# Ten of eleven FFN down products of the third layer as seven block products each, and three moved instructions

## The chip, the cores and the metric

The kernel is written instruction by instruction for one core of one Trainium2 chip. TensorE (PE) does the matmuls, VectorE (DVE), ScalarE (ACT) and GpSimd (POOL) work on their results, SyncE (SP) issues most of the loads. The metric is the device time of one execution in microseconds (us); the time of before is the median of three runs.

## The reference, cut to what matters

Three layers run one after the other on 256 tokens of width 1024, all in fp32. The third layer is a hybrid of an mLSTM and dilated window attention with eight heads in three groups; it ends in this FFN, whose hidden width is 2816:

```python
    merged = g_a * (y_a @ w_proj_a) + g_b * (y_b @ w_proj_b)
    x = x + merged @ w_out
    hf = rmsnorm(x, norm_ffn_g)
    x = x + (jax.nn.silu(hf @ w_gate) * (hf @ w_up)) @ w_down
    return x
...
    return rmsnorm(x, norm_final_g)
```

## The kernel before, in words

**Three matmuls for one.** Every fp32 operand is split into a high part (ACT copies it to a rounded format, line 1580, `whi`) and a low part (DVE or POOL subtracts the high part from the whole, lines 2139 and 1549, `wlo`). A product is then high x high + high x low + low x high: `three`, lines 555 to 557.

**Weights.** They come in chunks of 1 MB (128 x 2048) in the order of their use. SP loads a chunk into one of two raw buffers as soon as the low part of the chunk two places back is made; ACT writes its high part into one of three split buffers when PE is done with the chunk three places back; DVE makes the low part. Each engine works its queue strictly in the order in which it is written, so these steps stand by hand between the other work.

**The FFN.** Eleven steps of 256 hidden features. In each step PE makes the gate product and the up product (`wide_step`: 48 matmuls of 256 columns each, into banks 4 or 5 and 6 or 7 by turns) and the down product of the step before (`ffn_down`: 2 token blocks x 2 column halves x 2 blocks of 128 hidden features x 3 = 24 matmuls of 512 columns, added up over all steps in banks 0 to 3). DVE scales the gate by the norm (L2781), ACT takes its silu (L2087), DVE multiplies by up (L2787), ACT and DVE split the product (L2091, L2791), and both split the three next weight chunks between these. At the end DVE adds the four banks to the residual (L2152) and ACT, POOL and DVE make the final norm and store it.

**The mixing part of the third layer.** PE takes the chunks qa4, qa5, ka0, then the gates' columns (L1197, it needs an exponential that ACT makes), then for each of four mLSTM heads its matrices, a query chunk (qa0 to qa3) and the head's output (L1221, it needs what DVE makes of ACT's exponentials, L2640), then ka1 to ka5. The mean squares of the heads go to ACT for a root (`C.hms`, `C.hsd`) and back to DVE for a reciprocal (L2658). Later come the values (va0 to va2), the attention's exponentials by pairs of heads (`exponentials`) and the copies of the values out of PSUM (`token_copy`).

Of the kernel before, what the change touches and what calls it, by code (L numbers as in the profile page):

```python
# [23 lines left out]
P = 128  # L24
# [84 lines left out]
def program(nc, t):  # L109
# [8 lines left out]
    with ctx:  # L118
        raw = [sb(f"raw{i}", [P, SLOT]) for i in range(N_RAW)]
# [3 lines left out]
        arena = sb("arena", [P, 20480])  # L123
        xA = sb("xA", [P, 2, KT, SEQ], F32R)
        with nc.sbuf_tensor("xB", [P, 2, KT, SEQ], F32R) as xB, nc.sbuf_tensor("xC", [P, 3072], F32R) as xC:
            pass
        landing = sb("landing", [P, 7168])
        raw_bufs = [raw[0][:, :], raw[1][:, :]] + [landing[:, SLOT * i:SLOT * i + SLOT] for i in range(3)]
# [13 lines left out]
        st = sb("st", [P, 496])  # L142
        psum = ctx.enter_context(nc.psum_tensor("psum", [P, 8, 512], F32))
# [15 lines left out]
        late_junk = area(7168, 512)  # L159
# [15 lines left out]
        def add(name, loads, n, lo="pool"):  # L175

            chunks.append({"name": name, "loads": loads, "n": n, "lo": lo})
            return len(chunks) - 1
# [10 lines left out]
        def rows(name, w, k0, k, n, lo="pool"):  # L189
            add(name, [(0, k, n, 0, n, w[:, k0:k0 + k, :])], k * n, lo)  # L190
# [82 lines left out]
        for x, (kind, j) in enumerate(seq):  # L273
            lo = "pool" if x < 2 else "dve"
            if kind == "d":
                rows(f"ffn.d{j}", wd, 2 * j, 2, D, lo=lo)
            else:
                cols(f"ffn.{kind}{j}", wg if kind == "g" else wu, STEP * j, STEP, lo=lo)
# [4 lines left out]
        raw_sem = [sem(f"weights_landed{i}") for i in range(N_RAW + 3)]  # L283
        hi_sem = sem("weight_high_ready")
        lo_sem = {"pool": sem("weight_low_ready_pool"), "dve": sem("weight_low_ready_dve")}
        landed, count = [0] * NC, [0] * (N_RAW + 3)
        first_raws = (0, 1, 2, 3, 4, 0, 1, 2, 3, 4, 2)
        raw_of, prev_raw, last_raw = [0] * NC, [None] * NC, {}
        low, low_n = [0] * NC, {"pool": 0, "dve": 0}
        for c in range(NC):  # L290
            raw_of[c] = first_raws[c] if c < len(first_raws) else c % N_RAW
            prev_raw[c] = last_raw.get(raw_of[c])
            last_raw[raw_of[c]] = c
            count[raw_of[c]] += 16 * len(chunks[c]["loads"])
            landed[c] = count[raw_of[c]]
            low_n[chunks[c]["lo"]] += 1
            low[c] = low_n[chunks[c]["lo"]]
# [128 lines left out]
        prod_done, fhi_done, flo_done = sem("ffn_product_done"), sem("ffn_high_done"), sem("ffn_low_done")  # L426
        fdown_done = sem("ffn_down_done")
# [32 lines left out]
        silu_buf, prod_buf = area(4096, 2, 512), area(5120, 512)  # L460
        gate_buf, rs_row = area(5632, 2, 512), area(6656, SEQ)
        fin_g = area(8192, D)
        fin = area(10240, NB, D)

# [11 lines left out]
        late_scale = st[:, 282:284]  # L476
# [57 lines left out]
        def _(pe):  # L534
# [15 lines left out]
            def slot(c, k, n):  # L550
                v = [w[c % N_SPLIT][:, 0:k * n].rearrange("p (k n) -> p k n", n=n) for w in (whi, wlo)]
# [153 lines left out]

            def mlp(i):
# [145 lines left out]
            for part in range(2):  # L852
                if part:
                    pe.wait_ge(hi_sem, c + 1)
# [474 lines left out]
            names = [f"F.res{q}" for q in range(4)]  # L1329

            def wide_step(c, lo_count, free_count, b, tiles=None):
                pe.wait_ge(lo_sem[chunks[c]["lo"]], lo_count)
                if free_count is not None:
                    pe.wait_ge(prod_done, free_count)
# [7 lines left out]
            def ffn_down(c, lo_count, h_count, j2, start, last):  # L1342
                pe.wait_ge(lo_sem[chunks[c]["lo"]], lo_count)
                pe.wait_ge(flo_done, h_count)
                hb = xC[:, 1024 * j2:1024 * j2 + 1024].rearrange("p (s k n) -> p s k n", s=2, k=2)
                ins = down_products(c, lambda k, blk: hb[:, 0, k, blk * P:blk * P + P],
# [1488 lines left out]
```

## Time and profile before

| what | us |
|---|---|
| median of three runs | 1135.98 |
| lowest and highest run | 1134.36, 1136.65 |
| the profiled execution, its own time | 1137.27 |
| its span on the core | 1135.5 |

The span is what the profile covers, from the first to the last instruction; the execution's time has 1.8 us more around it. Times of the rows below count from the span's start. A view by time lists start, duration, engine, line, operation, output and inputs, and in brackets how long the engine had been idle and what ended that. PE's matmuls overlap, so the pace is read from their starts.

### The profile page before, as it was taken

How to read it: one execution, taken by the hardware profiler on the slowest of the kernel's cores; microseconds unless marked ns; L12 is line 12 of the kernel's file. 1: busy time of each engine (PE TensorE's matmuls, PEld its weight loads, DVE VectorE, ACT ScalarE, POOL GpSimd, SP SyncE). 2: the span in 40 equal slices, each digit the busy share in tenths (PEclk: the TensorE clock that was granted, in tenths of full speed). 3: DMA queues.
4: the chain of work that ended last, by engine and by line, in shares of the span. 5: the costliest groups of instructions: out<-in, count | busy, mean ns of one | idle time of the engine just before them, and what ended most of it. 6: DMA issues, size and time to landing. Idle time of an engine off the chain costs nothing.

```text
span 1135.5 us, 17776 instructions
## 1 busy us (share of the span) xinstructions
PE 1108.9 (98%) x7033; PEld 984.0 (87%) x7033; DVE 710.8 (63%) x998; ACT 584.0 (51%) x767; POOL 138.2 (12%) x104
## 2 busy tenths in 40 slices
PE   8999999999989999999999999999999999999997
PEld 7767888888878888888888999898899989999996
DVE  5865666656668656665556978466587565554554
ACT  5574644444679554444455546455555346443443
POOL 3542200000275340000030000000000011000001
PEclk8999999999999999999999999999999999999999
DMA  9735465555343246655544655436653544656552
GB/s 319 257 114 112 148 222 187 185 185 185 117 140 110 75 129 228 197 188 185 185 169 166 222 154 161 133 121 227 196 163 118 185 148 151 221 186 198 188 170 89
DMA packets 138782, 193.96 MB, mean 171 GB/s; under 512 B 7147, under 2 KB 112840, under 8 KB 138716
## 3 DMA queue, kind: packets, MB, share of 16 engines
q1 hardware_dynamic: 126796, 181.92, 48.7%
q10 hardware_dynamic: 11312, 11.05, 3.6%
q8 instruction: 45, 0.74, 0.3%
q0 software_dynamic: 608, 0.08, 0.1%
q14 instruction: 21, 0.17, 0.0%
HBM read 191.90 MB, written 6.37 MB: 175 GB/s over the span
## 4 chain that ended last, share of the span: by engine, by line
PE 79%; DVE 7%; ACT 6%; DMA 4%; issue 3%; ACTq 0%; POOL 0%; DVEq 0%; POOLq 0%
PE psum L555 20%; PE psum L556 19%; PE psum L557 19%; PE psum L722 9%; PE psum L723 5%; ACT arena L1566 3%; PE psum L643 2%; DMA skew_a<-tab_a 2%; ACT whi L1580 2%; DVE wlo L2139 2%; DVE psum L2517 1%; PE psum L1279 1%; DVE arena L2345 1%; PE psum L1252 1%; DMA raw<-in_a_w_in 1%
## 5 line engine op out<-in xcount | busy, mean ns | idle before, releaser
L2139 DVE TENSOR_TENSOR wlo<-raw,whi 128x2048 fp32r<-128x2048 f32 (+3 forms) x147 | 332.8, 2267 | 186.4 <-ACT whi L1580 185.5
L1580 ACT ACTIVATE whi<-raw 128x2048 fp32r<-128x2048 f32 (+3 forms) x167 | 312.2, 1872 | 247.6 <-PE psum L557 159.0
L555 PE MATMUL psum<-xA,whi 128*128 128x256 f32 x840 | 239.4, 285 | 2.7 <-DVE wlo L2139 1.7
L556 PE MATMUL psum<-xA,whi 128*128 128x256 f32 x840 | 237.6, 283 | 0.0
L557 PE MATMUL psum<-xA,wlo 128*128 128x256 f32 x840 | 237.6, 283 | 0.0
L1549 POOL TENSOR_TENSOR wlo<-raw,whi 128x288 fp32r<-128x288 f32 (+3 forms) x51 | 89.9, 1789 | 762.5 <-ACT whi L1580 762.3
L722 PE MATMUL psum<-xA,whi 128*128 128x512 f32 x512 | 181.9, 398 | 0.0
L555 PEld LDWEIGHTS psum<-xA,whi 128*128 128x128 f32 x840 | 160.3, 191 | 5.8 <-DVE wlo L2139 3.3
L556 PEld LDWEIGHTS psum<-xA,whi 128*128 128x128 f32 x840 | 160.4, 191 | 0.7
L557 PEld LDWEIGHTS psum<-xA,wlo 128*128 128x128 f32 x840 | 160.4, 191 | 0.1
L555 PE MATMUL psum<-whi,xC 128*128 128x512 f32 (+1 forms) x384 | 149.2, 388 | 1.5 <-DVE xC L2457 1.1
L556 PE MATMUL psum<-wlo,xC 128*128 128x512 f32 (+1 forms) x384 | 148.6, 387 | 0.0
L557 PE MATMUL psum<-whi,xC 128*128 128x512 f32 (+1 forms) x384 | 148.2, 386 | 0.0
L723 PE MATMUL psum<-xA,wlo 128*128 128x256 f32 x512 | 143.7, 281 | 0.0
L722 PEld LDWEIGHTS psum<-xA,whi 128*128 128x128 f32 x512 | 96.2, 188 | 23.2
L555 PE MATMUL psum<-whi,xA 128*128 128x512 f32 (+1 forms) x256 | 100.0, 391 | 0.4 <-POOL wlo L1549 0.4
L557 PE MATMUL psum<-whi,xA 128*128 128x512 f32 (+1 forms) x256 | 98.3, 384 | 0.0
L556 PE MATMUL psum<-wlo,xA 128*128 128x512 f32 (+1 forms) x256 | 98.2, 384 | 0.0
L723 PEld LDWEIGHTS psum<-xA,wlo 128*128 128x128 f32 x512 | 96.7, 189 | 1.2
L555 PEld LDWEIGHTS psum<-whi,xC 128*128 128x128 f32 x384 | 72.1, 188 | 16.9 <-issue 1.2
L557 PEld LDWEIGHTS psum<-whi,xC 128*128 128x128 f32 x384 | 72.1, 188 | 14.4
L556 PEld LDWEIGHTS psum<-wlo,xC 128*128 128x128 f32 x384 | 72.1, 188 | 12.5
(272 smaller groups left out, 1379.0 us busy)
## 6 DMA issues: line engine op xcount, KB each, us to landing
raw<-in_w_in SPq DMA_DIRECT2D x42, 1024.0 KB, 5.0
raw<-in_mlp_w_up SPq DMA_DIRECT2D x32, 1024.0 KB, 5.5
raw<-in_mlp_w_down SPq DMA_DIRECT2D x32, 1024.0 KB, 4.9
raw<-in_w_gate SPq DMA_DIRECT2D x11, 1024.0 KB, 5.1
raw<-in_w_up SPq DMA_DIRECT2D x11, 1024.0 KB, 5.2
raw<-in_w_down SPq DMA_DIRECT2D x11, 1024.0 KB, 4.9
landing<-in_a_w_o SPq DMA_DIRECT2D x4, 1024.0 KB, 9.1
raw<-in_b_w_o SPq DMA_DIRECT2D x4, 1024.0 KB, 5.0
```

The source lines that it names most:

```text
L555: nc.tensor.matmul(out, lh, rh, start=start, stop=False, skip_group_check=skip)
L556: nc.tensor.matmul(out, lh, rl, start=False, stop=False, skip_group_check=skip)
L557: return nc.tensor.matmul(out, ll, rh, start=False, stop=stop, skip_group_check=skip)
L643: ins = nc.tensor.transpose(out[0:m, n * P:n * P + P], src, ident[:, :])
L722: nc.tensor.matmul(out, hi[:, k, nt * P:nt * P + P], xA[:, :, k, :], start=k == 0, stop=False)
L723: ins = nc.tensor.matmul(out[:, 0:SEQ], lo[:, k, nt * P:nt * P + P], xA[:, 0, k, :], start=False, stop=k == KT - 1)
L1252: ins = nc.tensor.matmul(psum[:, bank[f"C.h{h}.S{n}"], x * w:x * w + w], C["qa"][r0:r0 + 64, g * 4 + i, blk * P:blk * P + P], C["ka"][r0:r ...
L1279: nc.tensor.matmul(out[r0:r0 + 64, s * P:SEQ], C["va"][:, s, (g * 8 + h) * 64:(g * 8 + h) * 64 + 64], pt[:, g, :], start=s == 0 and g == 0 ...
L1549: ins = T(wlo[c % N_SPLIT][:, at:at + step], raw_bufs[raw_of[c]][:, at:at + step], f(whi[c % N_SPLIT][:, at:at + step]), ALU.subtract)
L1566: ins = nc.scalar.activation(out, in_, func, **kw)
L1580: nc.scalar.activation(whi[c % N_SPLIT][:, 0:n], raw_bufs[raw_of[c]][:, 0:n], ACT.Copy).then_inc(hi_sem, 1)
L2139: V.tensor_tensor(wlo[c % N_SPLIT][:, 0:n], raw_bufs[raw_of[c]][:, 0:n], f(whi[c % N_SPLIT][:, 0:n]), ALU.subtract).then_inc(lo_sem["dve"], 1)
```

## The change

**The FFN's down product.** In steps 0 to 9 the product of a 2 x 2 block matrix of hidden values (two token blocks by two feature blocks of 128) with a 2 x 2 block matrix of weights (two feature blocks by two column halves of 512) is made from seven products instead of eight, by Winograd's form. It needs four sums of weight blocks (`weight_sums`, in the buffer `wsum`), four sums of hidden blocks (`hidden_sums`), the high and low parts of these and of the blocks that are used as they are, and seven banks, M1 to M7, that add up over the ten steps. The seven are put together at the end (`seven_sums`, `first_copy`), on the way to the residual. The last step is made as before, with eight products into the four residual banks (`four_products`).

With seven banks taken, gate and up share bank 0: PE makes gate, three of the seven products, up, the other four. The down weights leave the ring of raw and split buffers; they have two raw and two split buffers of their own, and the first of them is loaded before the first gate chunk. Buffers are laid out anew in SBUF.

```diff
-                ffn_down(c + 2, low[c + 2], p + 1, p % 2, p == 0, False)
...
+        seven = {"M1": (4, 1, 0), "M2": (3, 3, 2), "M3": (2, 7, 1), "M4": (1, 2, 6),
+                 "M5": (5, 4, 3), "M6": (6, 5, 5), "M7": (7, 6, 4)}
+        SEVEN = ("M1", "M6", "M7", "M5", "M2", "M3", "M4")
...
+                for m in order:
+                    b, x, w = seven[m]
+                    ins = three(psum[:, b, :], xh[:, x, :], xl[:, x, :], wh[:, w, :], wl[:, w, :], start, True, True)
...
+            seven_products(2, 0, ("M2", "M3", "M4", "M1", "M5", "M6"), None, True, None, 0)
+            pe.wait_ge(hidden_step, hidden_count(2, 1, 1))
+            seven_products(2, 0, ("M7",), None, True, None, 1)
...
+                wide_step(f"g{p + 1}", 0, count(lambda x: low[index[f"ffn.g{x + 1}"]]), (hidden_step, count(free_up)))
+                seven_products(2, p, SEVEN[:cut_at], loop, False, closing, 0)
+                wide_step(f"u{p + 1}", 0, count(lambda x: low[index[f"ffn.u{x + 1}"]]),
+                          (gate_scaled, count(lambda x: x + 2)))
+                seven_products(2, p, SEVEN[cut_at:], loop, False, closing, 1)
...
+                step(2, V.tensor_tensor(x[:, 6, :], x[:, 0, :], x[:, 1, :], ALU.subtract))
+                step(3, V.tensor_tensor(x[:, 4:6, :], x[:, 0::6, :], x[:, 2:3, :].to_broadcast([P, 2, P]), ALU.subtract))
+                V.tensor_tensor(x[:, 7, :], x[:, 3, :], x[:, 5, :], ALU.add).then_inc(hidden_step, 1)
...
+                step(1, V.tensor_tensor(wsum[:, 0:2, :], b[:, 0:1, :].to_broadcast([P, 2, 512]), b[:, 1:3, :], ALU.add))
+                step(2, V.tensor_tensor(wsum[:, 2, :], b[:, 1, :], wsum[:, 1, :], ALU.add))
+                V.tensor_tensor(wsum[:, 3, :], b[:, 3, :], wsum[:, 2, :], ALU.add).then_inc(down_sum, 1)
...
+                run(V.tensor_tensor(wsum[:, 1, :], psum[:, 6, :], wsum[:, 0, :], ALU.add), read[f"{n}.M6"])
+                scaled(1, 1, wsum[:, 0, :], late_scale)
```

**Three moves in the mixing part.** The exponential of the gates on ACT goes ahead of the split of qa0; the low part of ka3 on DVE ahead of the reciprocal; the copy of the first block of va2 on ACT between the exponentials of heads 0 and 1.

```diff
-            split_to("qa0")
             act.wait_ge(*done["C.mrow"])
             run(C["g"][:, 0, :], C["g"][:, 0, :], ACT.Exp, done["C.em"])
+            split_to("qa0")
             ahead("ka0")
...
             run(V.tensor_scalar(mrstd, mvar, 1.0 / 256, EPS, ALU.mult, ALU.add), done["C.hms"])
+            low_to(index["ka3"])
             dve.wait_ge(*done["C.hsd"])
...
             exponentials(0)
+            token_copy("va2", (0,))
             exponentials(1)
-            token_copy("va2")
+            token_copy("va2", (1,))
```

How this stands in the queues, at three places. ACT, in the mixing part before qa0 (1024 is the output gate's sigmoid, 4x256 the gates' exponential, `whi` the split of qa0 and then qa1). Before:

```order
L1566 ACTIVATE arena<-arena 128x1024 [waits conv_activated]
L1566 ACTIVATE arena<-arena 128x1024 [waits act_step]
L1580 ACTIVATE whi<-raw 128x2048 [waits bank4_full,weights_landed1,output_gate_ready]
L1566 ACT_TABLE_LOAD
L1566 ACTIVATE arena<-arena 4x256 [waits gate_steps_dve]
L1580 ACTIVATE whi<-raw 128x2048 [waits bank5_full,weights_landed0,gate_steps_act]
```

Now:

```order
L1686 ACTIVATE arena<-arena 128x1024 [waits conv_activated]
L1686 ACTIVATE arena<-arena 128x1024 [waits act_step]
L1686 ACT_TABLE_LOAD [waits gate_steps_dve]
L1686 ACTIVATE arena<-arena 4x256 [waits output_gate_ready]
L1700 ACTIVATE whi<-raw 128x2048 [waits bank4_full,weights_landed1,gate_steps_act]
L1700 ACTIVATE whi<-raw 128x2048 [waits bank5_full,weights_landed0]
```

The first split moved behind a table load and the exponential; the second stands where it did.

DVE, one step of the FFN (step 1 before; gate scaling, product, a weight low part, the product's low part, two weight low parts). Before:

```order
L2781 TENSOR_TENSOR arena<-psum,arena 128x512 [waits ffn_gate_up_full]
L2787 TENSOR_TENSOR arena<-psum,arena 128x512 [waits ffn_low_done,ffn_silu_done]
L2139 TENSOR_TENSOR wlo<-raw,whi 128x2048 [waits weight_high_ready]
L2791 TENSOR_TENSOR xC<-arena,xC 128x512 [waits ffn_high_done]
L2139 TENSOR_TENSOR wlo<-raw,whi 128x2048 [waits weight_high_ready] x2
```

Now (step 8; product, three hidden sums, three weight sums, the hidden low part, the low part of the plain weight blocks, the next gate scaling, the low part of the weight sums, two weight low parts):

```order
L3055 TENSOR_TENSOR down_raw<-psum,arena 128x512 [waits hidden_low_ready,ffn_silu_done,ffn_gate_up_full]
L2331 TENSOR_TENSOR down_raw<-down_raw 128x128 [waits hidden_sums_step]
L2332 TENSOR_TENSOR down_raw<-down_raw 128x256 [waits hidden_sums_step]
L2333 TENSOR_TENSOR down_raw<-down_raw 128x128 [waits hidden_sums_step]
L2346 TENSOR_TENSOR arena<-arena 128x1024 [waits down_weights_landed1]
L2347 TENSOR_TENSOR arena<-arena 128x512 [waits down_weight_sums_step]
L2348 TENSOR_TENSOR arena<-arena 128x512 [waits down_weight_sums_step]
L2370 TENSOR_TENSOR xB<-down_raw,xB 128x896 [waits hidden_high_ready]
L2362 TENSOR_TENSOR down_split<-arena,down_split 128x1536 [waits down_weight_high_ready]
L3046 TENSOR_TENSOR arena<-psum,arena 128x512 [waits ffn_gate_up_full]
L2354 TENSOR_TENSOR down_split<-arena,down_split 128x2048 [waits down_sum_high_ready]
L2314 TENSOR_TENSOR wlo<-raw,whi 128x2048 [waits weight_high_ready] x2
```

Six instructions of a step (`x2` counts as two) became thirteen; the three hidden sums, the three weight sums and the low part of the weight sums are new.

DVE, the end of the FFN, from the last hidden low part to the third residual add. Before:

```order
L2787 TENSOR_TENSOR arena<-psum,arena 128x512 [waits ffn_low_done,ffn_silu_done]
L2791 TENSOR_TENSOR xC<-arena,xC 128x512 [waits ffn_high_done]
L2152 SCALAR_TENSOR_TENSOR hres<-psum,st,hres 128x512 [waits bank0_full]
L2152 SCALAR_TENSOR_TENSOR hres<-psum,st,hres 128x512 [waits bank1_full]
L2152 SCALAR_TENSOR_TENSOR hres<-psum,st,hres 128x512 [waits bank2_full]
```

Now:

```order
L2370 TENSOR_TENSOR xB<-down_raw,xB 128x512 [waits hidden_high_ready,hidden_sums_step]
L2379 TENSOR_SCALAR st<-st 128x2
L2382 TENSOR_TENSOR arena<-psum,arena 128x512 [waits bank6_full,bank4_read,dve_step]
L2377 SCALAR_TENSOR_TENSOR hres<-arena,st,hres 128x512 [waits bank6_read]
L2385 SCALAR_TENSOR_TENSOR arena<-psum,arena 128x512 [waits bank7_full,dve_step]
L2377 SCALAR_TENSOR_TENSOR hres<-arena,st,hres 128x512 [waits bank7_read]
L2377 SCALAR_TENSOR_TENSOR hres<-psum,st,hres 128x512 [waits bank5_full,dve_step]
L2377 SCALAR_TENSOR_TENSOR hres<-psum,st,hres 128x512 [waits dve_step]
L2377 SCALAR_TENSOR_TENSOR hres<-arena,st,hres 128x512 [waits bank5_read]
L2377 SCALAR_TENSOR_TENSOR hres<-arena,st,hres 128x512 [waits dve_step]
L2400 SCALAR_TENSOR_TENSOR hres<-psum,st,hres 128x512 [waits bank0_full,dve_step]
L2400 SCALAR_TENSOR_TENSOR hres<-psum,st,hres 128x512 [waits bank1_full]
```

One small and eight wide instructions moved in between the last low part and the first residual add.

## Rows read from the trace of the kernel before

**Rows 1.** Page, section 1: busy time, share of the span, instructions of each engine.

```profile
PE 1108.9 (98%) x7033; PEld 984.0 (87%) x7033; DVE 710.8 (63%) x998; ACT 584.0 (51%) x767; POOL 138.2 (12%) x104
```

**Rows 2.** Table by stretch, one FFN step: PE, PEld, DVE, ACT, POOL, clock, DMA.

```profile
980.93:997.91 16.98, 16.98 (x122) 16.02 (x121) 10.75 (x7) 6.79 (x5) 0.00 (x0) 1.00 0.56 186
```

**Rows 3.** View by time, PE and DVE, in a step of the FFN.

```profile
1037.24 0.28 PE L555 MATMUL psum<-xA,whi 128*128 128x256 f32 x1
...
1048.75 0.40 PE L555 MATMUL psum<-whi,xC 128*128 128x512 f32 x1
...
1048.95 0.69 DVE L2781 TENSOR_TENSOR arena<-psum,arena 128x512 f32<-128x512 f32 x1 [1.52 <-PE psum L557]
```

**Rows 4.** View by time, PE, the four waits in the mixing part.

```profile
702.92 0.27 PE L1197 MATMUL psum<-ident,arena 4*128 4x4 f32 x1 [0.55 <-ACT arena L1566]
...
740.50 0.48 PE L1221 MATMUL psum<-arena 128*128 128x257 f32 x1 [0.28 <-DVE arena L2640]
...
755.30 0.39 PE L555 MATMUL psum<-xA,whi 128*128 128x256 f32 x1 [1.73 <-DVE wlo L2139]
...
810.64 0.35 PE L555 MATMUL psum<-xA,whi 128*128 128x256 f32 x1 [0.97 <-ACT arena L1566]
```

**Rows 5.** Groups by line, the FFN: busy us, mean ns | idle before.

```profile
L2139 DVE TENSOR_TENSOR wlo<-raw,whi 128x2048 fp32r<-128x2048 f32 x28 | 64.2, 2292 | 54.2 <-ACT whi L1580 54.2
L1580 ACT ACTIVATE whi<-raw 128x2048 fp32r<-128x2048 f32 x27 | 51.6, 1911 | 51.9 <-PE psum L557 39.4 <-DMA raw<-in_w_gate 8.7 <-DMA raw<-in_w_down 2.0
L2781 DVE TENSOR_TENSOR arena<-psum,arena 128x512 f32<-128x512 f32 x10 | 6.9, 690 | 10.8 <-PE psum L557 10.6
L2091 ACT ACTIVATE xC<-arena 128x512 fp32r<-128x512 f32 x10 | 6.1, 613 | 0.8 <-DVE arena L2787 0.8
```

**Rows 6.** View by time: two DVE instructions, the second waiting; then the tail.

```profile
909.50 0.68 DVE L2765 TENSOR_TENSOR arena<-psum,arena 128x512 f32<-128x512 f32 x1
910.22 0.69 DVE L2766 TENSOR_TENSOR arena<-arena 128x512 f32<-128x512 f32 x1
...
1119.65 0.69 DVE L2791 TENSOR_TENSOR xC<-arena,xC 128x512 fp32r<-128x512 f32 x1 [0.70 <-ACT xC L2091]
...
1125.90 0.63 ACT L1566 ACTIVATE arena<-hres 128x512 f32<-128x512 f32 x1 [0.64 <-DVE hres L2152]
...
1126.42 0.75 DVE L2152 SCALAR_TENSOR_TENSOR hres<-psum,st,hres 128x512 f32<-128x512 f32 x1 [0.61 <-PE psum L557]
1127.08 0.14 DVE L2189 TENSOR_SCALAR st<-st 128x1 f32<-128x1 f32 x1
...
1127.35 0.39 PE L557 MATMUL psum<-whi,xC 128*128 128x512 f32 x1
```

**Rows 7.** View by time, DVE, before and at the start of the FFN.

```profile
934.44 0.69 DVE L2155 TENSOR_TENSOR hres<-psum,hres 128x512 f32<-128x512 f32 x1 [7.08 <-PE psum L557]
...
955.32 0.68 DVE L2781 TENSOR_TENSOR arena<-psum,arena 128x512 f32<-128x512 f32 x1
```

**Rows 8.** View by time, ACT, SP's queue and DVE, behind qa0.

```profile
701.16 1.28 ACT L1566 ACT_TABLE_LOAD   x1
702.45 0.42 ACT L1566 ACTIVATE arena<-arena 4x256 f32<-4x256 f32 x1
...
703.56 0.37 SPq L1392 DMA_DIRECT2D raw<-in_w_in  x1
...
709.64 1.92 ACT L1580 ACTIVATE whi<-raw 128x2048 fp32r<-128x2048 f32 x1 [0.72 <-DMA raw<-in_w_in]
...
711.66 2.29 DVE L2139 TENSOR_TENSOR wlo<-raw,whi 128x2048 fp32r<-128x2048 f32 x1 [2.09 <-ACT whi L1580]
```

**Rows 9.** View by time, DVE and ACT, at ka3 and at va2.

```profile
749.06 0.17 DVE L2656 TENSOR_SCALAR st<-st 128x8 f32<-128x8 f32 x1 [1.44 <-ACT arena L1566]
...
807.59 0.62 ACT L1566 ACTIVATE arena<-arena,st 128x384 f32<-128x384 f32 x1 [0.44 <-DVE st L2701]
...
809.81 0.69 ACT L1566 ACTIVATE arena<-psum,st 128x512 f32<-128x512 f32 x1 [0.44 <-ACT arena L1566]
```

More of the change, by code:

```diff
@@ L1385, in _ @@
+            ffn_turn(1)
+            with pe.Fori(0, 3) as r:
+                for q in range(2):
+                    ps_ = [2 + 2 * y + q for y in range(3)]
+                    ffn_turn(ps_[0], (ps_, r))
+            ffn_turn(8)
+            ffn_turn(9, None, "F", 2)
+            four_products(2, "F")
         @block.sync
@@ L1582, in split_to, with first_copy @@
+            def first_copy(n):
+                act.wait_ge(*full[f"{n}.M1"])
+                nc.scalar.activation(wsum[:, 0, :], psum[:, 4, :], ACT.Copy).then_inc(read[f"{n}.M1"][0], 1)
             def split_to(name_or_index):
@@ L1585, in split_to @@
                     c = next_split[0]
[L1586 removed]
+                    if not chunks[c]["down"]:
+                        split_static(c)
                     next_split[0] += 1
@@ new lines, in _ @@
+            hidden_copy(2, 0)
+            down_high(2, 1, None, ("sum",))
+            gate_silu(1)
+            for w in "gu":
+                split_static(index[f"ffn.{w}2"])
+            ffn_step(1)
+            with act.Fori(0, 3) as r:
+                for q in range(2):
+                    ps_ = [2 + 2 * y + q for y in range(3)]
+                    ffn_step(ps_[0], (ps_, r))
+            for p in (8, 9):
+                ffn_step(p)
+            first_copy("F")
+            hidden_copy(2, NF - 1)
@@ new lines, in _ @@
+            gate_scale(0)
+            weight_sums(2, 1)
+            product(0)
+            hidden_sums(2, 0)
+            gate_scale(1)
+            hidden_rest(2, 0)
+            raw_low(2, 1)
+            sum_low(2, 1)
+            low_part(index["ffn.g2"])
+            product(1)
+            hidden_sums(2, 1)
+            low_part(index["ffn.u2"])
+            ffn_step(1, None, True)
+            with dve.Fori(0, 3) as r:
+                for q in range(2):
+                    ps_ = [2 + 2 * y + q for y in range(3)]
+                    ffn_step(ps_[0], (ps_, r))
@@ L2810, in _ @@
+            for p in (8, 9):
+                ffn_step(p)
+            product(NF - 1)
+            hidden_rest(2, NF - 1)
+            seven_sums("F")
             final_norm()
```

479 lines of the change are left out of this document (322 added, 157 removed).

## The prediction, made before the changed kernel was run

> **What bounds the kernel now.** I read the page's busy times first: TensorE (PE) has work for 1108.9 of 1135.5 us, VectorE (DVE) for 63% [rows 1]. So the kernel ends when PE ends, and an edit is worth what it takes from PE's row of matmuls or from the 27 us in which PE has nothing. The table by stretch then gives one step of the third layer's FFN: 16.98 us in which PE never idles, DVE works 10.75 and ScalarE (ACT) 6.79 [rows 2]. In PE's order of time the two 256-column products of a step begin at 1037.24 and the 512-column ones at 1048.75 [rows 3]: 96 small matmuls in 11.51 us (0.120 each), which leaves 5.47 us for the 24 large ones, 0.228 each. The granted clock of that stretch is 1.00, the 2.4 GHz level. Last, the waits of PE in the mixing part of the third layer: 702.92, 740.50, 755.30 and 810.64, idle for 0.55, 0.28, 1.73 and 0.97 [rows 4]. The view ends a matmul at its modelled end, 0.28 after its start where the next one follows after 0.12, so each of these gaps is 0.16 longer start to start: 0.7, 0.4, 1.9 and 1.1.
>
> **Fewer matmuls.** In ten of eleven steps eight block products become seven, each of three matmuls of 512 columns: 10 x 3 x 0.228 = 6.8 us less on PE. The last step keeps its 24. Nothing else is removed from PE, so this is the whole gain of the FFN. The Trainium skill ("TensorE: Matmul & The Clock Gate", section "Wait — 56ns, not 53.3ns?") puts a 512-column matmul at 215.7 ns start to start. By that, called an estimate, the gain would be 6.5 us; this trace has 0.228 for a matmul with its own weights, and I use that.
>
> **What DVE gets instead.** A DVE instruction costs 0.69 for 512 elements and 2.292 for 2048 [rows 5], so 0.156 + 1.043 ns per element. One step in the new order, by its elements: product 0.69; hidden sums of 128, 256 and 128: 0.29 + 0.42 + 0.29; weight sums of 1024, 512, 512: 1.22 + 0.69 + 0.69; low part of 896: 1.09; of 1536: 1.76; gate scaling 0.69; low part of 2048: 2.29; two weight low parts 4.58. That is 14.7 us, plus five waits on its own result at 0.03 to 0.04 (0.68 us at 909.50, the next at 910.22 [rows 6]): 14.9. PE needs 16.98 - 0.68 = 16.3 us for the new step, so DVE stays under it by 1.4 us. The sums read broadcast and strided operands. Gate scaling multiplies by a broadcast row already and costs the plain 0.69; as the dear end I take the 0.75 of the three-operand form at 1126.42 [rows 6], 9% on 4.3 us of sums: 15.3, still under. Below the plain price I find no reason to go. ACT gets 896, 1536, 2048 and 512 elements beside two whole copies of 1.91 [rows 5], under 9 us: covered.
>
> The order inside the step matters as much, because gate and up now share PSUM bank 0. After the gate product PE has nine matmuls (2.05 us) before the up product, and in them DVE must scale the gate: 0.2 until it starts (1048.95 against 1048.75 [rows 3]) and 0.69. After the up product it has twelve (2.74 us), against 0.2 + 0.69 for the product. DVE's low part of the sums and both weight low parts fit between (6.65 to 13.75 us of the step, up ending at 13.6), the rest of its work into the next gate product. I book no wait in the steady steps.
>
> **The start of the FFN.** Weight sums and a low part of step 0 (2.6 + 1.8 us) fall into DVE's wait of 7.08 us before 934.44 [rows 7] and cost nothing; without that cover they would delay the residual add by 4.4. The load of these weights now stands in SP's queue ahead of the first gate and up weights, whose buffers come free only with the low parts that end at 934.44 - 7.08 = 927.4 and a little before: nothing waits longer. ACT's extra copy stands between those of the two; POOL takes the second low part when its first is done, later than that. The other down weights have two buffers of their own and are loaded a step ahead, the bytes being the same. The new addresses in SBUF I price at nothing: no row ties a duration to an address. After that wait DVE is short. The first gate scaling stands at 955.32 [rows 7] and comes about 1.3 earlier, as both mean squares are now taken at once and ACT is free sooner. From its end at 954.7 DVE has the sums of step 1 (2.66), product (0.7), hidden sums (1.1), gate (0.7), a wait for ACT's copy and low part (1.4), low parts 1.76 + 2.29 + 2.2, product 0.7: 968.2. PE begins the seven products at 963.95 (twice 16.98 before 997.91 [rows 2]) and reaches the one that waits for this after 18 matmuls, at 968.05. Then DVE has 1.1 + 2.25 + 2.66 + 1.09 until 975.3, and PE, with M7 and the next gate product, comes at 974.65: 0.6 lost. The gate scaling at 977.75 makes PE wait another 0.4. Together 1.2 us, once; from step 2 on PE is the later one. Bounds: 0.3 (if the list closes up) to 3 (if each of the first three hand-overs is 0.6 worse).
>
> **The tail.** Before, the FFN ends in four residual adds, of which the third (1126.42) starts before the last matmul (1127.35) is over, and the mean follows at 1127.08 [rows 6]. In the new order eight DVE instructions come before these adds: 0.72 + 7 x 0.78 + 0.2 = 6.4 us. They start when the last hidden low part is done. After the last up product that takes 0.2 to begin, 0.69 for the product, 0.61 for ACT's copy [rows 5] and 0.69 for the low part (as at 1119.65 [rows 6]), 2.3 us with the gaps, and PE meanwhile has 15 matmuls (3.4) and then 24 (5.5). So the sums end 0.2 us before PE does, the third add starts 1.1 us after PE's end instead of 1.2 before it, and the squares of the second add (as at 1125.90 [rows 6]) make it 0.3 more: 2.6 us longer. A rule speaks on this: the Trainium skill ("VectorE: DVE Perf Modes", section "The DRAIN you can't avoid") says that a semaphore between two DVE instructions costs nothing. By that, called an estimate, the chain would shrink to back-to-back pitch and the tail to about 2 us; the rows show 0.72 for an instruction of 0.68 that the next one waits for, so I stay at 2.6. Bounds 1.5 to 3.5.
>
> **The third layer's mixing, three moves.**
> (a) The exponential of the gates goes ahead of ACT's copy of the next weights (qa0). PE's wait of 0.7 at 702.92 goes [rows 4]. But the weight copy now comes after a table load and the exponential, 1.28 + 0.42 = 1.7 us later [rows 8], and so does DVE's low part behind it. That low part frees the buffer for a load: the DMA issues at 703.56, and ACT is waiting for it at 709.64, DVE for ACT at 711.66 [rows 8]. From there a chain over DVE, ACT and PE runs through four heads, and at the fourth PE waits for it (740.50 [rows 4]). So the 1.7 us come out there: minus 0.7 at 702.92, plus 1.7 at 740.50.
> (b) DVE's low part of ka3 goes ahead of the reciprocal, right behind 749.06 [rows 9]; PE waits 1.9 us for it at 755.30 [rows 4]. With (a) PE arrives 1.7 later and finds it ready: (a) and (b) together give 0.2.
> (c) The first value copy goes ahead of the second exponentials. The bank is full 2.7 us (twelve matmuls) before PE comes to its wait at 809.5, ACT idles 0.44 before 807.59, and PE waits for the copy at 809.81 [rows 4, 9]. That wait of 1.1 goes.
> Together 1.3 us less; bounds 0.5 (something else late behind ka3) to 3.0 (the load is not late after all).
>
> **The sum.** -6.8 + 1.2 + 2.6 - 1.3 = -4.3 us. The profiled execution took 1137.27 for a span of 1135.5, 1.3 above the median of the runs, 1135.98; taken off the median this is **1131.7 us**. What a measurement of this kernel tells from no change is about 0.2%, 2.3 us.
>
> **Rivals.**
> 1. The load of (a) is not late, or PE has slack I don't see: the mixing gives 3.0. For it: PE's wait at 740.50 is only 0.4, so the chain binds by little. Against: ACT's wait names the DMA. 1130.0. Chance 0.2.
> 2. The hand-overs through bank 0 cost PE some 0.3 us in each steady step: 8 x 0.3 = 2.4, with a start of 2: 1134.9, no change that can be told. For it: three engines hand over twice a step where before two banks took turns. Against: 1.1 and 1.7 us of room by the rows. Chance 0.14.
> 3. Slower: DVE becomes the bound of the steps. It decides from 16.3 us of DVE work in a step, and the kernel is slower by 0.2% from 17.0 (nine steps x 0.73 us over). If the sums over broadcast, strided operands ran at half speed they would add 4.3 us: 19.2, nine times 2.9 over: 26 us more, 1158. For it: no row shows these forms. Against: the broadcast of the gate scaling is free. Chance 0.06.
> The forecast has 0.6.
>
> **How the numbers follow.** The forecast's own range is 1130.3 to 1133.3, from the bounds of start and tail. The range takes in rival 1 below and most of rival 2 above: 1129.0 to 1135.0, with the rest, about 0.15, outside it. Faster by over 0.2% (below 1133.7): all of rival 1, nearly all of the forecast, little of rival 2: 0.82. Within 0.2%: 0.12. Slower: 0.06.
>
> **What would show it.** In the new profile: a step of 16.3 us between gate products with no PE idle from the third step on; DVE 14 to 15 us busy per step; one wait of 0.5 us or more on DVE behind the second gate product; the weight copy of qa0 at about 700.9 and PE waiting longer than before at the fourth head's product; no wait at ka3 or behind va2; some 10.5 us from the last matmul to the end instead of 7.9. Wrong would be a wait in every step, a tail as before, or PE past the fourth head at 740.5 or earlier.

## The result, and the profile after

| | median us | lowest to highest | ratio to before, 95% interval |
|---|---|---|---|
| before | 1135.52 (4 runs) | 1134.36 to 1136.65 | |
| the change, first measurement | 1127.58 (4 runs) | 1127.08 to 1129.00 | 0.9934 [0.9923, 0.9946] |
| the change, measured again beside another set of before (1135.02) | 1129.44 (6 runs) | 1127.15 to 1130.20 | 0.9944 [0.9932, 0.9956] |

The change is faster, by 7.9 us in the first measurement where 4.3 was forecast: 1127.58 lies below the range of 1129.0 to 1135.0. The direction was right, the size was not. By the two ratios the gain is 6.4 and 7.5 us, by the medians 5.6 and 7.9.

The page of the change, busy times, against [rows 1]:

```profile
PE 1101.4 (98%) x7003; PEld 976.9 (87%) x7003; DVE 769.9 (68%) x1077; ACT 601.3 (53%) x778; POOL 138.3 (12%) x104
```

PE has 7.5 us less and DVE 59 us more. PE is still the engine that sets the end.

To see where the time went I cut both profiles at the same matmuls. **A** is the last one of the second layer's MLP up products, **B** the first of the heads' matrices (right behind the gates' columns), **C** the first of the fourth head's output, **D** the first attention matmul that uses the values, **E** the first FFN down product. Two of these rows, A and B, before:

```profile
578.72 0.40 PE L722 MATMUL psum<-xA,whi 128*128 128x512 f32 x1
...
703.84 0.56 PE L1205 MATMUL psum<-arena,pick_row 4*128 4x384 f32 x1
```

The same two, and C, D and E, in the change:

```profile
575.14 0.40 PE L825 MATMUL psum<-xA,whi 128*128 128x512 f32 x1
...
699.65 0.56 PE L1308 MATMUL psum<-arena,pick_row 4*128 4x384 f32 x1
...
737.60 0.70 PE L1324 MATMUL psum<-arena 128*128 128x257 f32 x2 [0.38 <-DVE arena L2896]
...
820.33 0.44 PE L1382 MATMUL psum<-arena 128*64 128x256 f32 x2
...
957.49 0.40 PE L616 MATMUL psum<-down_split,xB 128*128 128x512 f32 x1
```

Every profile of this study, cut in the same way (us; "last" is PE's last matmul, "end" the end of the span; each line is one profiled execution):

| profile | up to A | A to B | B to C | C to D | D to E | E to last | last to end | A to end |
|---|---|---|---|---|---|---|---|---|
| before | 578.72 | 125.12 | 36.67 | 85.92 | 137.35 | 163.57 | 8.14 | 556.77 |
| before, again (b2) | 578.95 | 125.12 | 37.85 | 84.54 | 137.34 | 163.58 | 8.14 | 556.57 |
| before, again (b3) | 576.97 | 125.12 | 37.83 | 84.55 | 137.35 | 163.56 | 8.15 | 556.56 |
| **the change** | 575.14 | 124.51 | 37.95 | 82.73 | 137.16 | 157.77 | 10.42 | 550.54 |
| the change, again (a2) | 577.34 | 124.50 | 37.99 | 82.72 | 137.16 | 157.77 | 10.42 | 550.57 |
| e1, three moves alone | 577.29 | 124.51 | 38.39 | 82.72 | 137.34 | 163.56 | 8.13 | 554.65 |
| e2, seven products alone | 577.27 | 125.12 | 36.43 | 85.91 | 137.16 | 157.78 | 10.41 | 552.81 |
| e3, (a) undone | 576.96 | 125.13 | 37.75 | 82.62 | 137.16 | 157.78 | 10.66 | 551.09 |
| e4, early sums | 575.12 | 124.50 | 38.00 | 82.75 | 137.16 | 157.79 | 8.01 | 548.21 |
| e5, early sums, (a) undone | 578.24 | 125.12 | 36.26 | 82.76 | 137.16 | 157.80 | 7.94 | 547.04 |
| e6, early sums, heads reordered | 575.16 | 124.51 | 36.22 | 82.61 | 137.16 | 157.81 | 7.94 | 546.26 |
| e7, e6 and a start reordered | 576.33 | 124.50 | 36.22 | 82.62 | 137.16 | 157.78 | 7.95 | 546.23 |

From A on, a kernel repeats itself within 0.2 us, and the change is 6.2 us shorter (556.77 - 550.54): 2.5 in the mixing (A to D: -0.61, +1.28, -3.19), 6.0 in the FFN on PE (D to E -0.19, E to last -5.80), and 2.3 given back in the tail. Up to A no edit was made, and there executions differ by nearly 4 us. The pair of profiles first compared was close to the widest: 3.58 us of its 9.8 lie before A. Followed matmul by matmul, all twelve profiles keep their distances to within 0.1 us between 70 and 296 us and again from 410 us to A; what differs arises in the first 70 us and between 296 and 410 us. The dips of the granted clock shown at the end lie in these two stretches, but they don't account for all of it: e1 has no dip ahead of 322 us and is by then 1.4 us behind e4, which has none either.

The median of e2 below counts a run of 5869.59 us, one of its six, the cause of which is not known; its ratio leaves that run out.

**One FFN step** of the change (985.23, a steady one, and 962.45, the first), against [rows 2]:

```profile
985.23:1001.55 16.32, 16.32 (x119) 15.45 (x118) 14.28 (x13) 8.56 (x6) 0.00 (x0) 1.00 0.57 195
962.45:979.48 17.03, 16.74 (x118) 15.42 (x117) 16.55 (x16) 8.50 (x6) 0.00 (x0) 1.00 0.68 230
```

The steady step is 16.32 us where 16.3 was forecast, PE never idles in it and DVE works 14.28 where 14.7 was counted. The first has 0.7 more, most of it in one wait. PE's row, and the DVE row that it waits for:

```profile
968.65 0.47 PE L616 MATMUL psum<-down_split,xB 128*128 128x512 f32 x1 [0.29 <-DVE xB L2370]
```

```profile
967.42 1.08 DVE L2370 TENSOR_TENSOR xB<-down_raw,xB 128x896 fp32r<-128x896 f32 x1
```

**The mixing part.** PE at the gates' columns and at the second and third head's product of the change (the fourth is C, above), against [rows 4]:

```profile
698.74 1.05 PE L1300 MATMUL psum<-ident,arena 4*128 4x4 f32 x8
...
717.49 0.48 PE L1324 MATMUL psum<-arena 128*128 128x257 f32 x1 [0.27 <-DVE arena L2896]
...
727.54 0.70 PE L1324 MATMUL psum<-arena 128*128 128x257 f32 x2 [0.38 <-DVE arena L2896]
```

The wait at the columns is gone, and three of the four heads wait for DVE where before only the last one did. ACT, SP's queue and DVE behind qa0, against [rows 8]:

```profile
695.64 1.28 ACT L1686 ACT_TABLE_LOAD   x1
696.94 0.42 ACT L1686 ACTIVATE arena<-arena 4x256 f32<-4x256 f32 x1
697.39 3.71 ACT L1700 ACTIVATE whi<-raw 128x2048 fp32r<-128x2048 f32 x2
...
701.72 0.37 SPq L1494 DMA_DIRECT2D raw<-in_w_in  x1
...
706.75 1.91 ACT L1700 ACTIVATE whi<-raw 128x2048 fp32r<-128x2048 f32 x1 [0.41 <-DMA raw<-in_w_in]
...
708.77 2.29 DVE L2314 TENSOR_TENSOR wlo<-raw,whi 128x2048 fp32r<-128x2048 f32 x1 [1.78 <-ACT whi L1700]
```

DVE at ka3 and ACT at the two copies of va2, against [rows 9]:

```profile
746.15 0.17 DVE L2912 TENSOR_SCALAR st<-st 128x8 f32<-128x8 f32 x1 [1.44 <-ACT arena L1686]
746.36 2.29 DVE L2314 TENSOR_TENSOR wlo<-raw,whi 128x2048 fp32r<-128x2048 f32 x1
748.57 0.20 DVE L2915 RECIPROCAL st<-st 128x8 f32<-128x8 f32 x1
```

```profile
802.69 0.69 ACT L1686 ACTIVATE arena<-psum,st 128x512 f32<-128x512 f32 x1 [0.44 <-ACT arena L1686]
...
805.63 0.69 ACT L1686 ACTIVATE arena<-psum,st 128x512 f32<-128x512 f32 x1 [0.45 <-ACT arena L1686]
```

Neither place has a row of PE with a wait any more.

**The tail** of the change, DVE and PE's last matmul, against [rows 6]:

```profile
1106.81 0.69 DVE L3055 TENSOR_TENSOR down_raw<-psum,arena 128x512 f32<-128x512 f32 x1 [6.45 <-PE psum L618]
1108.28 0.69 DVE L2370 TENSOR_TENSOR xB<-down_raw,xB 128x512 fp32r<-128x512 f32 x1 [0.77 <-ACT xB L1737]
1108.88 0.16 DVE L2379 TENSOR_SCALAR st<-st 128x2 f32<-128x2 f32 x1
1109.08 0.69 DVE L2382 TENSOR_TENSOR arena<-psum,arena 128x512 f32<-128x512 f32 x1
...
1115.25 2.07 DVE L2400 SCALAR_TENSOR_TENSOR hres<-psum,st,hres 128x512 f32<-128x512 f32 x3
1117.61 0.15 DVE L2445 TENSOR_SCALAR st<-st 128x1 f32<-128x1 f32 x1 [0.28 <-ACT arena L1686]
...
1118.45 0.60 DVE L2455 TENSOR_SCALAR arena<-arena,st 128x512 f32<-128x512 f32 x1
```

```profile
1115.25 0.39 PE L618 MATMUL psum<-down_split,xB 128*128 128x512 f32 x1
```

The final sums run from 1108.88 to 1115.25, and the three adds of the banks stand behind them in one row (x3), where before each came as soon as PE had closed its bank. DVE was idle for 6.45 us just ahead of the last product.

### The profile page after: what moved, and what is told of

The parts are those of the page before. It is cut to its first block, busy times and chain, and to the rows that moved or that the text cites. A ratio compares the mean times of both kernels' runs of the same rounds, so it can differ in the third digit from the quotient of the medians.

```text
span 1125.7 us, 17842 instructions
## 1 busy us (share of the span) xinstructions
PE 1101.4 (98%) x7003; PEld 976.9 (87%) x7003; DVE 769.9 (68%) x1077; ACT 601.3 (53%) x778; POOL 138.3 (12%) x104
## 4 chain that ended last, share of the span: by engine, by line
PE 77%; DVE 7%; ACT 7%; DMA 4%; issue 3%; POOL 1%; SPq 0%; ACTq 0%; DVEq 0%; POOLq 0%
PE psum L616 19%; PE psum L617 19%; PE psum L618 19%; PE psum L825 9%; PE psum L826 5%; ACT arena L1686 4%; ACT whi L1700 2%; PE psum L704 2%; DMA skew_a<-tab_a 2%; DVE wlo L2314 2%; PE psum L1355 1%; PE psum L1382 1%; DMA raw<-in_a_w_in 1%; PE psum L734 1%; DVE arena L2840 1%
## 5 line engine op out<-in xcount | busy, mean ns | idle before, releaser
L2314 DVE TENSOR_TENSOR wlo<-raw,whi 128x2048 fp32r<-128x2048 f32 (+3 forms) x136 | 307.0, 2264 | 128.7 <-ACT whi L1700 127.7
L1700 ACT ACTIVATE whi<-raw 128x2048 fp32r<-128x2048 f32 (+3 forms) x156 | 290.1, 1868 | 187.1 <-PE psum L618 125.3
L616 PE MATMUL psum<-whi,xC 128*128 128x512 f32 (+1 forms) x296 | 115.2, 389 | 1.5 <-DVE xC L2713 1.1
L617 PE MATMUL psum<-wlo,xC 128*128 128x512 f32 (+1 forms) x296 | 114.9, 388 | 0.0
L618 PE MATMUL psum<-whi,xC 128*128 128x512 f32 (+1 forms) x296 | 114.6, 387 | 0.0
L1811 ACT ACTIVATE arena<-psum 128x512 f32<-128x512 f32 x32 | 19.1, 598 | 99.4 <-PE psum L826 99.3
L616 PEld LDWEIGHTS psum<-whi,xC 128*128 128x128 f32 x296 | 56.0, 189 | 13.5 <-DVE xC L2713 1.1
L618 PEld LDWEIGHTS psum<-whi,xC 128*128 128x128 f32 x296 | 56.0, 189 | 11.0
```

Source lines behind the costliest of these rows:

```text
L616: nc.tensor.matmul(out, lh, rh, start=start, stop=False, skip_group_check=skip)
L617: nc.tensor.matmul(out, lh, rl, start=False, stop=False, skip_group_check=skip)
L618: return nc.tensor.matmul(out, ll, rh, start=False, stop=stop, skip_group_check=skip)
L1700: nc.scalar.activation(whi[split_of[c]][:, 0:n], raw_bufs[raw_of[c]][:, 0:n], ACT.Copy).then_inc(hi_sem, 1)
L1811: nc.scalar.activation(half_buf[:, j2, :].rearrange("p (a b) -> p a b", b=SEQ), psum[:, 4 + 2 * j2:6 + 2 * j2, SEQ:512], ACT.Copy).then_in ...
L2314: V.tensor_tensor(wlo[split_of[c]][:, 0:n], raw_bufs[raw_of[c]][:, 0:n], f(whi[split_of[c]][:, 0:n]), ALU.subtract).then_inc(lo_sem["dve"], 1)
```

## The experiments

Theory P says that each part is worth what this first trace shows behind A, and that the rest lies ahead of A, where executions of one kernel differ. Theory F is my forecast, with the load behind qa0 late by the whole 1.7 us. Theory L gives the rest, up to 3.6 us, to the new layout of SBUF.

**e1, the three moves alone.** The kernel before, with the second diff of the section on the change and nothing else.

> The kernel before with the three moves alone (eight block products, old layout of SBUF). Theory P (every part is worth what the trace of the changed kernel shows for it): the mixing part ends 2.5 us earlier, 1133.0; PE reaches the fourth head's product some 0.7 us later than before, and the waits of 1.9 at ka3 and 1.1 behind va2 are gone. Theory F (my forecast, with the load of qa2 late by the whole 1.7 us): 1.3 us, 1134.2. Theory L (the rest of the gain, 3.6 us in the first layer, hangs on the new layout): this profile has the granted clock of 0.50 from about 11.4 to 18.1 us, as in the profile of before. If it hangs on the execution alone, the dip may be there or not.

Measured: 1133.73 us, 0.9979 [0.9969, 0.9988] of before (1136.21): 2.4 us less by the ratio. From A on it is 2.1 shorter. Its load behind qa0, that of qa2, took 5.47 us from issue to use, a little more than the 5.03 in the change, and the second head's product waits longer, so that the fourth head comes 1.1 us later than before, counted from A, where P had 0.7:

```profile
720.08 0.70 PE L1221 MATMUL psum<-arena 128*128 128x257 f32 x2 [0.72 <-DVE arena L2641]
```

The size is nearer to P's 2.5; F's 1.3 lies just outside the interval, which reaches from 1.4 to 3.5 us. The dip of the clock that L wanted at 11 us was not there, with the old layout.

**e2, the seven products alone.** The changed kernel with that diff undone.

> The changed kernel with the three moves undone (seven products and new layout alone). Theory P: 6.0 us less on PE in the FFN and 2.3 us more in the tail, 3.7 together: 1131.8; PE waits again at the gates' columns, the fourth head, ka3 and va2 (0.7, 0.4, 1.9, 1.1). Theory L: the new layout takes away 1.7 to 3.6 us more in the first layer, 1128.2 to 1130.1, with no dip of the granted clock between 11 and 18 us. Forecast on record for these parts: 3.0, so 1132.5.

Measured: 1131.77 us, 0.9958 [0.9945, 0.9971]: 4.8 us less by the ratio, between P and L; the interval, 3.3 to 6.2 us, takes in P's 3.7 and the low end of L. From A on 3.96 less, P's 3.7 and 0.2 to 0.3 in the heads (B to C 36.43, where the load of qa2 took 5.84 us from issue to use instead of 6.08). Three of the four waits are back as said, the one at the fourth head is 0.2 instead of 0.4:

```profile
701.48 1.05 PE L1300 MATMUL psum<-ident,arena 4*128 4x4 f32 x8 [0.55 <-ACT arena L1686]
...
753.63 0.39 PE L616 MATMUL psum<-xA,whi 128*128 128x256 f32 x1 [1.72 <-DVE wlo L2313]
...
808.95 0.36 PE L616 MATMUL psum<-xA,whi 128*128 128x256 f32 x1 [0.97 <-ACT arena L1686]
```

Behind A the two halves add up: 2.1 + 4.0 = 6.1 against 6.2 for the whole. So by one profile of each, moves and products don't act on each other.

**e3, move (a) alone undone.**

```diff
-            act.wait_ge(*done["C.mrow"])
-            run(C["g"][:, 0, :], C["g"][:, 0, :], ACT.Exp, done["C.em"])
             split_to("qa0")
+            act.wait_ge(*done["C.mrow"])
+            run(C["g"][:, 0, :], C["g"][:, 0, :], ACT.Exp, done["C.em"])
```

> The changed kernel with move (a) alone undone: ACT copies qa0 before the gates' exponential again. Theory P: PE waits 0.7 at the gates' columns again, but the load of qa2 is issued 1.7 us earlier against PE, and the waits of 0.4 to 0.55 at the second, third and fourth head's product go; net 0.7 us faster than the changed kernel, 1126.9. Rival: the load is no bound and (a) is worth its 0.7: 1128.3.

Measured: 1129.40 us, 0.9934 [0.9922, 0.9947], the ratio that the change itself had: no difference can be told. The trace says why the forecast of P was not seen: 551.09 from A, with the granted clock at half right behind the gates' columns. The table by stretch of e3, the dip and the stretch behind it:

```profile
704.20:707.60 3.40, 3.40 (x19) 3.40 (x18) 2.37 (x4) 1.23 (x3) 0.00 (x0) 0.54 0.90 272
707.60:711.00 3.40, 3.40 (x30) 3.40 (x30) 2.00 (x2) 1.52 (x1) 0.00 (x0) 1.00 0.75 263
```

PE gets through 19 matmuls at 0.54 and 30 at 1.00. B to C is 37.75 where e2, with ACT in the same order and no dip, has 36.43: the dip took 1.3 us (the 17 matmuls that start in that first stretch take 3.40 us in e3 and 2.02 in e2), and e3 without it would have 549.8, 0.8 below the change, about what P said. One profile does not show it by itself; e5 does.

**e4, early sums.** Five of the final sums go ahead of the last product, M7 ahead of the last up product.

```diff
-            ffn_turn(9, None, "F", 2)
+            ffn_turn(9, None, "F", 3)
...
+            first_sums("F")
             product(NF - 1)
             hidden_rest(2, NF - 1)
-            seven_sums("F")
+            last_sums("F")
```

> The changed kernel with five of the DVE instructions of the final sums (those of M1, M6, M7) ahead of the last hidden product, where DVE is idle for 6.45 us, and M7 ahead of the last up product on PE. Theory P: the tail is longer than before because these sums hold up the residual adds; third add and squares move to where they stood before against PE's last matmul: 2.1 us faster than the changed kernel, 1125.5, with some 8.3 us from the last matmul to the end instead of 10.4. Rival: the tail is set by ACT's squares and the store: no change, 1127.6.

Measured: 1125.92 us, 0.9913 [0.9900, 0.9926]; last matmul to end 8.01, 2.41 us less than in the change, where P had 2.1. DVE:

```profile
1101.67 0.69 DVE L2382 TENSOR_TENSOR arena<-psum,arena 128x512 f32<-128x512 f32 x1 [1.16 <-ACT arena L1742]
...
1107.61 0.69 DVE L3058 TENSOR_TENSOR down_raw<-psum,arena 128x512 f32<-128x512 f32 x1 [2.95 <-PE psum L618]
...
1112.82 2.31 DVE L2403 SCALAR_TENSOR_TENSOR hres<-psum,st,hres 128x512 f32<-128x512 f32 x3
1115.18 0.15 DVE L2448 TENSOR_SCALAR st<-st 128x1 f32<-128x1 f32 x1
```

PE's last matmul starts at 1115.32, so the mean is taken before PE ends, as in the kernel before. The tail was the sums on DVE, and nothing else: all that the change lost there comes back, without a change on PE (E to last 157.79).

**a2, the change once more.**

> The changed kernel once more. Theory P (the parts are worth what its first trace showed, 6.2 us behind the second layer, and the rest of the first difference is the state of one execution at its start): from the last rotation of the second layer (578.72 us into the profile of before, 575.14 into that of the change) to the end 550.5 us again, while the time up to there moves by 1 to 3 us with the places where the granted clock falls to 0.50; against before 6 to 8 us. Theory L (the new layout is worth 3.6 us in the first layer): that first stretch is again 3 us shorter than 578.7.

Measured: 1129.44 us, 0.9944 [0.9932, 0.9956]: 6.4 us less by the ratio, 5.6 by the medians, where P had 6 to 8. From A to the end 550.57 against 550.54, up to A 577.34 against 575.14. P holds for the parts, which repeat to 0.03 us; the stretch ahead of them does not. It is 1.4 us shorter than in the first profile of before, not the 3 of L.

**e5, early sums and (a) undone.** e4 with the diff of e3.

> The kernel with the early sums and move (a) undone too. Theory P: PE waits 0.7 at the gates' columns and hardly at the heads' products; from the last matmul of the second layer to the end 0.7 us less than with the early sums alone (548.2), so 547.5 us, and 1125.2 in time. Rival ((a) is worth its 0.7): 548.9 and 1126.6.

Measured: 1126.10 us, 0.9918 [0.9905, 0.9931]. From A on 547.04, 1.17 less than e4: 0.62 more at the columns, 1.74 less in the heads. So at the heads (a) costs more than it wins at the columns, by 1.1 where P had 0.7. By time alone e4 and e5 can't be told apart (0.9913 and 0.9918, beside different sets of before).

**e6, the divisors of a head first.** (a) is kept; DVE makes the three divisors of each block of a head before the next weight low part.

```diff
-                attention_copy(f"qa{h}")
                 for blk in range(NB):
...
                     run(V.reciprocal(mrec[:, c:c + 1], mden[:, c:c + 1]), done[f"C.rec{h}"] if blk else None)
+                attention_copy(f"qa{h}")
```

> The kernel with the early sums, (a) kept, and DVE's three divisors of a head ahead of its next weight low part. Theory P: the waits at the second to fourth head's product (0.44 to 0.55 each start to start) come from a round of ACT's split, DVE's low part, divisors and ACT's copies that takes 10.06 us where PE takes 9.41; with the divisors first the round is some 8.8 and the waits go: 1.3 us less than with the early sums alone, 546.9 us from the second layer to the end, 1124.6 in time. Rival (the load of qa2 alone holds the heads up): the wait at the second head stays and 0.4 at most is won.

Measured: 1124.19 us, 0.9908 [0.9895, 0.9921]. From A on 546.26, 1.95 less than e4, more than P's 1.3, and PE waits at no head:

```profile
717.08 0.59 PE L1324 MATMUL psum<-arena 128*128 128x257 f32 x2
...
726.49 0.59 PE L1324 MATMUL psum<-arena 128*128 128x257 f32 x2
```

They are 9.41 apart, PE's own pace. The load of qa2 comes as late as in the change (ACT's split at +7.03 from B against +7.10), so it does not hold the heads up by itself, and the rival falls. With the old order and the earlier load, in e5, the heads are 9.41, 9.40 and 9.44 apart. So the waits need both, the late load and DVE's low part ahead of the divisors. The gain of (a) at the columns is kept too, so this order is better than undoing (a).

**e7, the start of the FFN.** In step 1 the hidden low part goes ahead of the weight sums of step 2.

```diff
+                if begun:
+                    hidden_rest(2, p, loop)
                 if p < NF - 2:
                     weight_sums(2, p + 1, ahead_of(loop))
-                hidden_rest(2, p, loop)
+                if not begun:
+                    hidden_rest(2, p, loop)
```

> As the kernel before it in this list, and the hidden low part of step 1 ahead of the weight sums of step 2 on DVE. Theory P: PE's wait of 0.45 in front of the first seven products of step 1 goes, 0.3 to 0.6 us less: 546.5 us from the second layer to the end, 1124.2 in time. Rival: the gate scaling of step 2 is late instead and PE waits for it by as much: no change.

Measured: 1124.30 us, 0.9905 [0.9891, 0.9920]; from A on 546.23 against 546.26. The rival was right: the wait only moved to the up product, which needs bank 0 to be scaled:

```profile
970.26 0.36 PE L616 MATMUL psum<-xA,whi 128*128 128x256 f32 x1 [0.48 <-DVE arena L3049]
```

In that step DVE has work for 16.55 us of 17.03 in the change, as the table by stretch shows above, more than the 16.32 of a steady step. So less work in it should help more than another order; this one other order alone was tried.

**b2 and b3, the kernel before twice more.**

> The kernel before once more, one look. Theory P: from the last matmul of the second layer to the end 556.8 us again, plus or minus 0.3 (by the time that the load of qa2 takes), and up to there anything from 575 to 579 us, as in the eight profiles of the new layout (575.1 to 578.2). Theory L (the old layout is slower at the start): 578 us or more up to there, and the granted clock at 0.50 from about 11.3 us.

> The same once more, with the same expectations: 556.8 us behind the second layer by both theories; up to there 575 to 579 us by theory P, 578 us or more by theory L.

Measured: 556.57 and 556.56 from A, and 578.95 and 576.97 up to A. The second is in the middle of what the new layout gives (575.12 to 578.24), which speaks against L. So does the dip that L tied to the old layout: e3 and e5, with the new one, have it too, from about 11 us. It is not settled: the four profiles of the old layout have 577.98 up to A in the mean, the eight of the new 576.45, and the ranges overlap. By the times, the first measurement leaves 1.7 us for L (7.9 against P's 6.2), the second nothing (5.6, from 1135.02 and 1129.44). An effect of the layout is not shown, and one of about 1 us is not excluded.

The fastest kernels are e6 and e7, 10 to 11 us below before; e6 has less that is new.

## Why the prediction was wrong in size

Behind A the forecast was -4.3 and the traces have -6.2. Of the 4.1 us between 1131.7 and 1127.58, then, 1.9 lie behind A, 1.0 of them in one term, the delay that move (a) brings. The other 2.2 are in no term of the sum (point 7).

1. **The step that failed: the load in (a).** I wrote that ACT's copy of qa0 comes 1.7 us later, and so the load behind it, and that "the 1.7 us come out there", at the fourth head. Counted from A, the fourth head's product came 0.67 later (-0.61 + 1.28), not 1.7. The first half of the step happened. Counted from B, the DMA is issued at +2.07 where before it was at -0.28 (703.56 [rows 8] against 703.84): 2.35 later, the 1.7 and the 0.6 by which PE is early. But ACT starts the split at +7.10 instead of +5.80, only 1.30 later, and B to C grows by 1.28. From issue to use the load took 5.03 us, against 6.08 in [rows 8], which I had carried over as if it were fixed. In the six profiles with (a) it takes 4.96 to 5.47, in the six without 5.39 to 6.08. The DMA view of that time, before and then in the change, shows one difference, a packet on the queue for instructions:

```profile
q1 hardware_dynamic: 1339, 1.35, 73.6%
q8 instruction: 1, 0.02, 1.1%
```

```profile
q1 hardware_dynamic: 1249, 1.26, 79.9%
```

In all six profiles without (a) this packet starts 0.8 to 1.4 us after the load is issued; in the six with (a) it is over before the load's first packet. It goes with long loads elsewhere too: of the loads of the same tensor that share no time, from 1 us after their issue, with another load or such a packet, 225 in the twelve profiles, each took 4.75 to 5.36 us from issue to landing, and twelve near 610 us, one in each profile, with such a packet 0.9 to 2.4 us after the issue, took 5.41 to 6.28. A packet more than 4 us behind the issue mostly went with the usual time. So the row that I carried over was probably long by this packet, which lies ahead of the load once (a) has moved it; no run moved the packet alone, so this is not shown.

The Trainium skill ("DMA: Bandwidth & Descriptors", section "Measured (HBM→SBUF, 128 partitions, SWDGE, issued from GpSimd)") gives 6.15 us for 1 MB on another path; for loads issued by SP these rows decide. The median of this tensor's loads over the whole program, 5.0 us on the page of before, would have been nearer, as one instance is a poor price for a term that is counted against a wait of 0.4. So the mixing gave 2.5 instead of 1.3, most of the way to the 3.0 of rival 1, which supposed no delay at all. I also expected a wait at the fourth head alone; the three that came are those that e6 explains.
2. **(b) and (c) as said.** The waits of 1.9 and 1.1 are gone; C to D has 3.19 less in the change, 3.20 in e1. (a) and (b) together give 0.61 - 1.28 + 1.9 = 1.2, where I had 0.2 because of point 1 (1.9 - 1.7: the 0.7 at the columns, which I also wrote down, is not in that figure, as PE would have waited it out at the fourth head).
3. **Fewer matmuls: right.** A steady step is 16.32 us. 30 x 0.228 = 6.84, and PE's part of the FFN is 5.99 shorter: what stands between is the start.
4. **The start: 0.85 instead of 1.2.** The 0.15 at M7 is there (21 matmuls from E in 4.96 us instead of 4.79), and the 0.6 for the second product (0.45 in one gap, 0.2 in the nine behind it). The 0.4 at the gate scaling did not come, as PE was late enough by then: DVE starts it at 970.09, and PE goes on with the up product at 970.92 without a wait. Take the first wait away, as in e7, and the second is there.
5. **DVE in the steps: right.** Sums over broadcast and strided operands cost the plain price; the groups of the steps in the change, a sum of 1024 and one of 256 elements:

```profile
L2346 DVE TENSOR_TENSOR arena<-arena 128x1024 f32<-128x1024 f32 x4 | 4.9, 1218 | 0.0
...
L2332 DVE TENSOR_TENSOR down_raw<-down_raw 128x256 f32<-128x256 f32 x8 | 3.4, 425 | 0.3
```

I had 1.22 and 0.42. With that, rival 3 falls; rival 2 falls by the steps without a wait. The 4.3 us of sums, from which I priced the dear end and rival 3, are wrong: the six sums that I listed come to 3.6.
6. **The tail: 2.3 instead of 2.6.** Mean behind PE's end: 1117.61 - 1115.48 = 2.1, before 0.5 ahead of it: the 2.6 as counted. The 0.35 came back behind it, where the first scaling of the result takes 0.60 at 1118.45 and took 0.98 in the kernel before:

```profile
1127.92 0.98 DVE L2199 TENSOR_SCALAR arena<-arena,st 128x512 f32<-128x512 f32 x1
```

The chain is 0.78 for an instruction of 0.75, as the rows had said. The rule that I had weighed (the Trainium skill, "VectorE: DVE Perf Modes", section "The DRAIN you can't avoid") has no such gap and would make the tail about 2. The trace does not agree: it has 0.03 to 0.04 between two instructions of the chain, and three adds of the same form that don't wait for each other (1115.25, 2.07 us together) are 0.66 apart, against 0.78 in the chain. What was less than 2.6 came from that scaling.
7. **The sum.** The terms in their measured size: -6.84 + 0.85 + 2.3 - 2.5 = -6.2, which makes 1129.8 off the 1135.98. The second measurement has 1129.44. That the first one has 1127.58 is not explained by any part of the change: its profile and that of before differ by 3.58 us in the stretch up to A, which the sum put at nothing. With the right size for the load alone the forecast would have been about 1130.7, and 1127.58 still below the range: that the first measurement came out so low is chance as far as the traces show, or in part L, which is open. The range was drawn from the unknown costs of the parts and had nothing for this stretch, though the three runs of before already spread over 2.3 us.

That the wait at the fourth head would be longer was right, and so was the signature in ACT's order. "PE past the fourth head at 740.5 or earlier" came true at 737.60 and was a bad test, since the time up to A moves by more than what it should tell; it had to be counted from a matmul nearby. Counted from A, the fourth head came later than before, as forecast, by less.

## What to carry to other kernels

Compare two profiles from a matmul just ahead of the first edit, not from the start of the span: here that took the scatter from nearly 4 us down to 0.2. Price a DMA that stands on a chain by the spread of its like in the profile, not by its one instance, and see what else is on the queues while it runs. When work is taken off PE and put on DVE, look at where DVE is idle just before its longest chain at the end: moving five sums into such a gap won 2.4 us, more than a third of the whole gain of the change.

## What the runs showed of the hardware

The granted clock falls in single stretches, and whether it does differs between executions of the same kernel. Stretches of the kernel before in the first layer, and of the change at the same time:

```profile
9.60:11.30 1.70, 1.69 (x15) 1.69 (x16) 1.20 (x4) 1.70 (x5) 1.57 (x4) 1.00 1.11 342
11.40:18.10 6.70, 6.55 (x32) 6.30 (x30) 4.48 (x3) 5.21 (x10) 0.00 (x0) 0.50 1.09 356
```

```profile
11.40:18.10 6.70, 6.45 (x47) 5.43 (x48) 5.29 (x6) 5.28 (x12) 0.00 (x0) 1.00 1.07 396
```

At 0.50, the level of 1.2 GHz, PE gets through 32 matmuls where it gets through 47 at 1.00. The windows are the same in time, not in work; the thirty matmuls that start in that stretch of before take 6.8 us there and 4.0 in the change. In both kernels PE had waited for about 2 us until 9.6 or 9.2. Of the same program, b3 has its dip from 10.3 us, and b2 has none there; near 320 or 340 us ten of the twelve profiles have one, e4 and the first of before none.

The wait of 0.7 us at the gates' columns is such a place too. In b2, before and in the dip:

```profile
703.20:705.10 1.90, 1.90 (x12) 1.35 (x13) 1.18 (x2) 1.85 (x1) 0.00 (x0) 1.00 0.12 24
705.20:708.50 3.30, 3.30 (x13) 2.93 (x13) 3.02 (x3) 0.21 (x1) 0.00 (x0) 0.50 0.94 302
```

Of the six profiles with that wait three have the dip (b2, b3, e3), of the six without it (the kernels with (a)) none. In the kernel before it costs nothing in the end: B to C is 1.2 us longer, but the wait at ka3 is shorter by 1.4. In e3, where (b) has taken that wait away, nothing gives it back. If the wait brings the dip, then, a short wait can cost more than its length, and whether it does hangs on the slack behind it. That the wait causes the dip was not tested by itself, and three of six against none of six is little to go by.
